# Gathering an expert's two rows as one row of 8 KB, pick by pick, in a decoder block on eight cores

## The chip, the cores and the metric

The kernel runs on all 8 cores of one Trainium2 chip. Each core has five engines with instruction streams of their own (PE or TensorE for matrix multiplies, DVE or VectorE, ACT or ScalarE, POOL or GpSimd, SP or SyncE) and 16 transfer engines (DMA) between the chip's memory and the core's on-chip memory. The metric is the device time of the slowest core in microseconds (us), the median over runs.

## What is computed

One decoder layer for 256 tokens of width 1024: a combined input projection, a short convolution beside an attention over 8 heads, an output projection with a residual, and then an expert layer, in which each token picks for each of 8 heads the best 16 of 16384 experts. An expert is one row of `peer_down` and one row of `peer_up`, 1024 float32 (4 KB) each. All is float32. The part that the change touches:

```python
qry = (xc @ w_query).reshape(PEER_CHUNK, PEER_HEADS, PEER_DKEY)
s1 = jnp.einsum("chd,hnd->chn", qry[..., :half], sub_keys1)
s2 = jnp.einsum("chd,hnd->chn", qry[..., half:], sub_keys2)
v1, i1 = lax.top_k(s1, PEER_TOPK)
v2, i2 = lax.top_k(s2, PEER_TOPK)
cand = (v1[..., :, None] + v2[..., None, :]).reshape(...)
cidx = (i1[..., :, None] * PEER_NKEYS + i2[..., None, :]).reshape(...)
top_s, pos = lax.top_k(cand, PEER_TOPK)
eidx = jnp.take_along_axis(cidx, pos, axis=-1)
g = jax.nn.softmax(top_s, axis=-1)
u = expert_down[eidx]
act = jax.nn.gelu(jnp.einsum("chkd,cd->chk", u, xc), approximate=False)
vv = expert_up[eidx]
return jnp.einsum("chk,chkd->cd", g * act, vv)
```

The result is added to the stream and normed once more. The picks depend on the data, so no row can be read before its selection is done.

## The kernel before

**Tiling.** Each core owns 32 tokens (`OWN`). In the expert layer the 128 partitions hold 32 tokens times 4 groups of heads (`GROUPS`), and two rounds (`ROUNDS`, r = 0 and 1) cover the 8 heads. So one instruction gathers, for one round and one pick j of 16 (`TOPK`), 128 rows of 4 KB, 512 KB in all: `indirect_dma_start` at L281, with the row numbers in a column of the tile `expert`. There are 2 rounds x 2 tables x 16 picks = 64 gathers on each core.

**The ring.** `ring` is a buffer of 20 slots (`RING`), each 4 KB on each of 128 partitions. First SyncE streams 48 weight units of 512 KB through it (L231), in the order in which the stages use them; then GpSimd's gathers go through the same slots. Gather number g goes to slot g mod 20, and GpSimd waits until the slot's former content is used: by a weight stage (`unit_used`), by the dot of a down row (`dot_ready`), or by the matmuls of an up row (`up_used`). Every engine works through its own list in the order written; semaphores tie the lists together.

**Order of the expert layer.** TensorE makes the queries of round 0 and 1 from the last 16 weight units and scores the keys; ScalarE copies queries and scores out (L365 to L369). VectorE selects (the function `best_keys` at L499 to L511 and `best_pairs` at L516 to L525, each pick list in two halves of 8, then L537): round 0, then round 1. Each half that is ready lets GpSimd issue gathers. GpSimd issues in the order down rows of round 0, up rows of round 0, down rows of round 1, up rows of round 1. After both selections VectorE runs the 16 dots of round 0 (L548: row times x, with the sum in `dots`), ScalarE bends the 16 sums at once (gelu, L380), VectorE multiplies with the gates (L551) and lays the weights out as small matrices (`spread`, L554), and TensorE multiplies each pick's spread with the up rows, 8 matmul instructions for a pick (L575, called with `end_ps`), adding up in one bank. Then the same for round 1. The closing norm (L383, L560 to L563, L761) and the store of the result (L255) end the kernel. L57 is the end of the block.

Of the kernel before, what the change touches and what calls it, by code (L numbers as in the profile page):

```python
# [30 lines left out]
GATHERS = 2 * ROUNDS * TOPK  # L31
# [16 lines left out]
def gather_at(r, table, j):  # L48

    return UNITS + (2 * r + table) * TOPK + j  # L50


def block_kernel(nc, all_T, residual, stream, keys, columns, hidden, gains, down, up, out):
# [3 lines left out]
    with ctx:  # L57
# [77 lines left out]
        dots = sb("dots", [P, ROUNDS, TOPK])  # L135
        gelu = sb("gelu", [P, ROUNDS, TOPK])
        weights = sb("weights", [P, ROUNDS, TOPK])
        spread = sb("spread", [P, ROUNDS, TOPK, OWN])
# [44 lines left out]
        gathered = [sem(f"gathered{s}") for s in range(RING)]  # L183
# [31 lines left out]
        def wait_gather(eng, g):  # L215

            eng.wait_ge(gathered[g % RING], 16 * ((g - UNITS) // RING + 1))
# [40 lines left out]
        @block.gpsimd  # L258
        def _(pool):

            pool.iota(distance[:, :], [[1, P]], base=P, channel_multiplier=-1).then_inc(iota_ready, 1)
            pool.iota(iota[:, :], [[1, TOPK]], base=0, channel_multiplier=0).then_inc(iota_ready, 1)
            for n in range(SPLIT0, QB0):
                if low_by_pool(n):
                    low(pool, n, lo_by_pool)
            for r in range(ROUNDS):
                for table, rows in enumerate((down, up)):
                    for j in range(TOPK):
                        if table == 0 and j % EARLY == 0:
                            pool.wait_ge(experts_ready, 2 * r + j // EARLY + 1)  # L270
                        g = gather_at(r, table, j)
                        before = g - RING
                        if before < UNITS:

                            pool.wait_ge(unit_used, before + 1)
                        else:

                            r0, table0, j0 = ((before - UNITS) // (2 * TOPK), (before - UNITS) // TOPK % 2,
                                              (before - UNITS) % TOPK)
                            pool.wait_ge(up_used if table0 else dot_ready, r0 * TOPK + j0 + 1)  # L280
                        pool.indirect_dma_start(  # L281
                            ring[:, g % RING, :], None, rows,
                            bass.IndirectOffsetOnAxis(ap=expert[:, r, j:j + 1], axis=0)
                        ).then_inc(gathered[g % RING], 16)

        @block.scalar
        def _(act):
# [73 lines left out]
            act.wait_ge(ffn_rstd_ready, 1)  # L361
            for r in range(ROUNDS):
# [10 lines left out]
            for r in range(ROUNDS):  # L373
                act.wait_ge(peak_ready, r + 1)
                act.activation(gates[:, r, :], best[:, r, :], ACT.Exp, bias=neg_peak[:, r:r + 1],
                               accum_out=gate_sum[:, r:r + 1]).then_inc(gates_ready, 1)
            act.preload_act_table(ACT.Gelu)
            for r in range(ROUNDS):
# [3 lines left out]
            act.wait_ge(up_used, ROUNDS * TOPK)  # L382
# [5 lines left out]
        def _(dve):  # L388
# [139 lines left out]
            for r in range(ROUNDS):  # L528
# [10 lines left out]
            dve.wait_ge(gates_ready, ROUNDS)  # L539
            link(dve.reciprocal(gate_inv, gate_sum))  # L540
            dve.wait_ge(wide_ready, 1)
            for r in range(ROUNDS):
                for j in range(TOPK):

                    g = gather_at(r, 0, j)
                    wait_gather(dve, g)
                    row = ring[:, g % RING, :]
                    dve.scalar_tensor_tensor(row, row, 1.0, x_wide[:, :, :].rearrange("p c n -> p (c n)"),  # L548
                                             ALU.mult, ALU.mult, accum_out=dots[:, r, j:j + 1]).then_inc(dot_ready, 1)
                dve.wait_ge(gelu_ready, r + 1)  # L550
                link(dve.scalar_tensor_tensor(weights[:, r, :], gates[:, r, :], gate_inv[:, r:r + 1], gelu[:, r, :],  # L551
                                              ALU.mult, ALU.mult))

                dve.tensor_tensor(spread[:, r], sel.unsqueeze(1).to_broadcast([P, TOPK, OWN]),  # L554
                                  weights[:, r, :].unsqueeze(2).to_broadcast([P, TOPK, OWN]),
                                  ALU.mult).then_inc(spread_ready, 1)

# [8 lines left out]
        def _(pe):  # L566
# [186 lines left out]
            for r in range(ROUNDS):  # L753
                pe.wait_ge(spread_ready, r + 1)
                for j in range(TOPK):
                    g = gather_at(r, 1, j)
                    wait_gather(pe, g)
                    quarters(spread[:, r, j, :], ring[:, g % RING, :], end_ps, False,
                             r == ROUNDS - 1 and j == TOPK - 1).then_inc(up_used, 1)
# [70 lines left out]
```

## Time and profile before

| | |
|---|---|
| median of 3 runs | 209.01 us (208.94 to 209.89) |
| profiled execution, span of its slowest core | 205.3 us |
| spans of the 8 cores in it | 199.8 to 205.3 us |
| TensorE busy (matmul) | 102.7 us, 50% |
| VectorE busy | 82.3 us, 40% |
| GpSimd busy | 80.6 us, 39% |
| ScalarE busy | 33.3 us, 16% |
| bytes moved by the core's transfers | 61.31 MB, mean 299 GB/s |

The profile is one execution, seen on the slowest of its eight cores, here core 4. The span goes from the first to the last instruction. The page cuts it into 40 slices of 5.13 us and gives the busy share of each engine in a slice in tenths; the chain of waits follows the work that ended last back to the start; windows give the busy time of each engine in a stretch, with the granted TensorE clock (1.00 is 2.4 GHz, 0.50 is 1.2 GHz) and the share in which the 16 transfer engines were busy. Times within the trace are from the start of the span.

### The profile page before, as it was taken

How to read it: one execution, taken by the hardware profiler on the slowest of the kernel's cores; microseconds unless marked ns; L12 is line 12 of the kernel's file. 1: busy time of each engine (PE TensorE's matmuls, PEld its weight loads, DVE VectorE, ACT ScalarE, POOL GpSimd, SP SyncE). 2: the span in 40 equal slices, each digit the busy share in tenths (PEclk: the TensorE clock that was granted, in tenths of full speed). 3: DMA queues.
4: the chain of work that ended last, by engine and by line, in shares of the span. 5: the costliest groups of instructions: out<-in, count | busy, mean ns of one | idle time of the engine just before them, and what ended most of it. 6: DMA issues, size and time to landing. Idle time of an engine off the chain costs nothing.

```text
span 205.3 us, 2060 instructions; the slowest of 8 cores (199.8 to 205.3 us)
## 1 busy us (share of the span) xinstructions
PE 102.7 (50%) x810; PEld 48.0 (23%) x810; DVE 82.3 (40%) x192; ACT 33.3 (16%) x56; POOL 80.6 (39%) x73
## 2 busy tenths in 40 slices
PE   0069999999884877654000007356500000664682
PEld 0049988743432213112000002011000000110110
DVE  1178544003073002946989990000159777100001
ACT  2186453124211202031030000000000000200001
POOL 1003134000000000077788887777777888600000
PEclk9999999999997555785555557955555555555555
DMA  3999999999999999999999999999999999999610
GB/s 58 277 318 331 358 322 334 338 339 322 284 323 338 358 294 300 355 280 285 291 339 315 320 334 307 321 301 349 305 328 344 335 337 320 331 330 310 241 45 26
DMA packets 17202, 61.31 MB, mean 299 GB/s; under 512 B 2052, under 2 KB 2308, under 8 KB 17192
## 3 DMA queue, kind: packets, MB, share of 16 engines
q0 software_dynamic: 9216, 33.56, 50.6%
q1 hardware_dynamic: 7832, 27.60, 41.6%
q8 instruction: 6, 0.10, 0.2%
q14 instruction: 4, 0.03, 0.1%
q10 hardware_dynamic: 144, 0.01, 0.1%
HBM read 61.04 MB, written 0.13 MB: 298 GB/s over the span
## 4 chain that ended last, share of the span: by engine, by line
DMA 26%; POOL 25%; PE 22%; issue 20%; DVE 2%; ACT 1%; POOLq 1%; SPq 0%; DVEq 0%
POOL ring L281 25%; DMA ring<-in_up,expert 21%; DMA ring<-in_stream 5%; PE psum L575 4%; PE psum L590 3%; PE psum L649 2%; PE psum L630 2%; PE psum L632 2%; PE psum L631 2%; PE psum L598 1%; PE psum L600 1%; PE psum L599 1%; POOLq L57 1%; PE psum L619 1%; PE psum L665 1%
## 5 line engine op out<-in xcount | busy, mean ns | idle before, releaser
L575 PE MATMUL psum<-ring,spread 128*32 128x256 f32 x256 | 32.0, 602 | 74.4 <-DVE spread L554 57.2
L281 POOL DMA_INDIRECT ring<-in_down,expert x32 | 32.5, 1015 | 60.6 <-DVE expert L525 51.2
L548 DVE SCALAR_TENSOR_TENSOR ring<-ring,x_wide 128x1024 f32<-128x1024 f32 x32 | 38.0, 1222 | 31.2 <-DMA ring<-in_down,expert 30.9
L281 POOL DMA_INDIRECT ring<-in_up,expert x32 | 40.4, 1264 | 9.7 <-issue 9.4
L575 PEld LDWEIGHTS psum<-ring,spread 128*32 128x32 f32 x256 | 6.8, 139 | 99.4 <-DVE spread L554 58.8
L225 POOL TENSOR_TENSOR lo<-ring,hi 128x1024 fp32r<-128x1024 f32 x3 | 7.2, 2397 | 27.4 <-ACT hi L301 27.4
L575 PE MATMUL psum<-ring,ffn_T 128*32 128x256 f32 x128 | 14.9, 575 | 5.6 <-DMA ring<-in_stream 5.0
L590 PE MATMUL psum<-h_T,ring 128*128 128x256 f32 x16 | 6.0, 556 | 12.2 <-DMA ring<-in_stream 12.2
L380 ACT ACTIVATE gelu<-dots,stats 128x16 f32<-128x16 f32 x2 | 0.6, 308 | 69.3 <-DVE ring L548 69.3
L560 DVE TENSOR_TENSOR x_att<-psum,gain_wide 128x256 f32<-128x256 f32 x1 | 0.4, 425 | 25.9 <-ACT ffn_squares L383 25.9
L301 ACT ACTIVATE hi<-ring 128x1024 fp32r<-128x1024 f32 x7 | 7.4, 1057 | 5.8 <-PE psum L600 4.5
L499 DVE MAX8 top<-scores 128x8 f32<-128x128 f32 x4 | 1.0, 285 | 17.9 <-ACT scores L369 17.9
L649 PE MATMUL psum<-ring,h_T 128*64 128x512 f32 x32 | 8.0, 607 | 0.0
L590 PEld LDWEIGHTS psum<-h_T,ring 128*128 128x128 f32 x16 | 4.6, 295 | 13.2 <-DMA ring<-in_stream 12.2
L575 PEld LDWEIGHTS psum<-ring,ffn_T 128*32 128x32 f32 x128 | 4.0, 144 | 15.2 <-DMA ring<-in_stream 13.1
L598 PE MATMUL psum<-h_hi,hi 128*128 128x256 f32 x24 | 7.0, 291 | 0.0
L435 DVE TENSOR_REDUCE stats<-psum 128x2 f32<-128x512 f32 x1 | 0.7, 692 | 15.4 <-PE psum L669 15.4
L600 PE MATMUL psum<-h_hi,lo 128*128 128x256 f32 x24 | 6.8, 283 | 0.0
L599 PE MATMUL psum<-h_lo,hi 128*128 128x256 f32 x24 | 6.8, 283 | 0.0
L630 PE MATMUL psum<-hi,h_hi 128*128 128x512 f32 x16 | 6.3, 397 | 0.0
L632 PE MATMUL psum<-hi,h_lo 128*128 128x512 f32 x16 | 6.2, 390 | 0.0
L631 PE MATMUL psum<-lo,h_hi 128*128 128x512 f32 x16 | 6.2, 389 | 0.0
(149 smaller groups left out, 137.1 us busy)
## 6 DMA issues: line engine op xcount, KB each, us to landing
ring<-in_stream SPq DMA_DIRECT2D x48, 512.0 KB, 18.1
x_T<-in_all_T SPq DMA_DIRECT2D x2, 512.0 KB, 8.6
squares_keys<-in_keys SPq DMA_DIRECT2D x2, 512.0 KB, 18.2
ring<-in_down,expert POOLq DMA_INDIRECT x32, 13.1
ring<-in_up,expert POOLq DMA_INDIRECT x32, 16.3
x_own<-in_residual SPq DMA_DIRECT2D x1, 128.0 KB, 18.1
out_x<-x_att SPq DMA_DIRECT2D x1, 128.0 KB, 1.7
mask<-in_hidden SPq DMA_DIRECT2D x1, 64.0 KB, 12.5
```

Of the source, the lines that this page charges most:

```text
L281: pool.indirect_dma_start(ring[:, g % RING, :], None, rows, bass.IndirectOffsetOnAxis(ap=expert[:, r, j:j + 1], axis=0)).then_inc(gathered ...
L301: act.activation(hi[:, n % SPLITS, :], ring[:, n % RING, :], ACT.Copy).then_inc(hi_ready, 1)
L548: dve.scalar_tensor_tensor(row, row, 1.0, x_wide[:, :, :].rearrange("p c n -> p (c n)"), ALU.mult, ALU.mult, accum_out=dots[:, r, j:j + 1] ...
L575: done = pe.matmul(target[c * OWN:(c + 1) * OWN, :], left, rows[:, c * QUARTER:(c + 1) * QUARTER], start=start, stop=stop)
L590: done = pe.matmul(target, ring[:, n % RING, k * P:(k + 1) * P], h_T[:, k, :], start=(k == 0), stop=(k == KC - 1))
L598: pe.matmul(target, hi[:, n % SPLITS, part], h_hi[:, k, :], start=(k == 0), stop=False)
L599: pe.matmul(target, hi[:, n % SPLITS, part], h_lo[:, k, :], start=False, stop=False)
L600: done = pe.matmul(target, lo[:, n % SPLITS, part], h_hi[:, k, :], start=False, stop=(k == KC - 1))
L630: pe.matmul(target, h_hi[:, k, part], hi[:, n % SPLITS, cols_], start=(k == 0), stop=False)
L631: pe.matmul(target, h_hi[:, k, part], lo[:, n % SPLITS, cols_], start=False, stop=False)
L632: done = pe.matmul(target, h_lo[:, k, part], hi[:, n % SPLITS, cols_], start=False, stop=(k == KC - 1))
L649: done = pe.matmul(ch_ps[i * NEAR:(i + 1) * NEAR, :], h_T[:, k, 0:NEAR], ring[:, n % RING, i * HALF_D:(i + 1) * HALF_D], start=(k == 0), s ...
```

## The change

The two tables become one, `experts`, whose row n is the down row and then the up row of expert n (8 KB). The ring's 20 slots are used as 10 pairs (`PAIRS`). One gather brings both rows of a pick into a pair, and the pair is free again when the matmuls of the pick are done. That holds for picks 0 to 29 of 32 (`WHOLE`); the last two picks (`APART`) are gathered by halves, the two down rows ahead of pick 29 and the two up rows at the very end, with row numbers 2n and 2n + 1 in `expert_apart`. So there are 30 gathers of 1 MB and 4 of 512 KB.

Each pick now runs by itself (`take`, `bend`): dot on VectorE, gelu of one column on ScalarE, `spread` on VectorE by the gelu and by the gate's share (`shares`, made once a round), 8 matmuls on TensorE. The first two picks (`LEAD`) are taken between the selections of round 0 and round 1, and ScalarE changes its function table between gelu and exponential there. The dots run in the order 0 to 28, 30, 31, 29 (`DOT_ORDER`), the matmuls in the order 0 to 31.

```diff
+def step_of(p):
+    return p if p < DOWN_STEP else p + 1
+def pair_of(step):
+    return (UNITS // 2 + step) % PAIRS
...
-            for r in range(ROUNDS):
-                for table, rows in enumerate((down, up)):
-                    for j in range(TOPK):
-                        if table == 0 and j % EARLY == 0:
-                            pool.wait_ge(experts_ready, 2 * r + j // EARLY + 1)
...
-                        pool.indirect_dma_start(
-                            ring[:, g % RING, :], None, rows,
...
+            def claim(step):
+                if step < PAIRS:
+                    pool.wait_ge(unit_used, UNITS - RING + 2 * step + 2)
+                else:
+                    pool.wait_ge(up_used, step - PAIRS + 1)
...
+            for p in range(WHOLE):
+                if p % EARLY == 0:
+                    pool.wait_ge(experts_ready, p // EARLY + 1)
...
+                claim(step_of(p))
+                pair = pair_of(step_of(p))
+                pool.indirect_dma_start(
+                    ring[:, 2 * pair:2 * pair + 2, :].rearrange("p h d -> p (h d)"), None, experts,
+                    bass.IndirectOffsetOnAxis(ap=expert[:, p // TOPK, p % TOPK:p % TOPK + 1], axis=0)
+                ).then_inc(gathered[pair], 16)
...
+            def bend(i):
+                p = DOT_ORDER[i]
+                act.wait_ge(dot_ready, i + 1)
+                act.activation(gelu[:, p:p + 1], dots[:, p:p + 1], ACT.Gelu, scale=ffn_rstd).then_inc(gelu_ready, 1)
...
-            for r in range(ROUNDS):
-                act.wait_ge(dot_ready, (r + 1) * TOPK)
-                act.activation(gelu[:, r, :], dots[:, r, :], ACT.Gelu, scale=ffn_rstd).then_inc(gelu_ready, 1)
+            for i in range(LEAD, PICKS):
+                bend(i)
...
+            def take(i):
+                p = DOT_ORDER[i]
+                if p < WHOLE:
+                    wait_whole(dve, p)
+                else:
+                    dve.wait_ge(down_landed[p - WHOLE], 16)
+                row = down_row(p)
+                dve.scalar_tensor_tensor(row, row, 1.0, x_wide[:, :, :].rearrange("p c n -> p (c n)"),
+                                         ALU.mult, ALU.mult, accum_out=dots[:, p:p + 1]).then_inc(dot_ready, 1)
+                dve.wait_ge(gelu_ready, i + 1)
+                dve.tensor_scalar(spread[:, p, :], sel, gelu[:, p:p + 1], shares[:, p // TOPK, p % TOPK:p % TOPK + 1],
+                                  ALU.mult, ALU.mult).then_inc(spread_ready, 1)
...
+            for p in range(PICKS):
+                pe.wait_ge(spread_ready, DOT_ORDER.index(p) + 1)
...
+                quarters(spread[:, p, :], up_row(p), end_ps, False, p == PICKS - 1).then_inc(up_used, 1)
```

What stands in a row on GpSimd after its early work, before (L281 is the gather; 128x1024 float32 are 512 KB):

```order
L281 DMA ring<-in_down,expert 128x1024 x16
L281 DMA ring<-in_up,expert 128x1024 x16
L281 DMA ring<-in_down,expert 128x1024 x16
L281 DMA ring<-in_up,expert 128x1024 x16
```

and now (L309 is the gather of whole rows, L303 and L315 those of the halves):

```order
L309 DMA ring<-in_experts,expert 128x2048 x29
L303 DMA ring<-in_experts,expert_apart 128x1024 x2
L309 DMA ring<-in_experts,expert 128x2048
L315 DMA ring<-in_experts,expert_apart 128x1024 x2
```

The up rows of a pick now come with its down row, and only those of the last two picks come behind.

VectorE from the end of the second selection on, before (L525 and L537 end it, L548 are the dots):

```order
L525 SCALAR_TENSOR_TENSOR expert<-picked 128x8
L537 TENSOR_SCALAR stats<-best 128x1
L540 RECIPROCAL stats<-stats 128x2
L548 SCALAR_TENSOR_TENSOR ring,dots<-ring,x_wide 128x1024 x16
L551 SCALAR_TENSOR_TENSOR weights<-gates,stats,gelu 128x16
L554 TENSOR_TENSOR spread<-same,weights 128x512
```

and now, from the end of the first selection (L582) to the beginning of the second (L544; L596 are the dots, L599 the spreads):

```order
L582 TENSOR_SCALAR stats<-best 128x1
L586 RECIPROCAL stats<-stats 128x1
L587 TENSOR_SCALAR shares<-gates,stats 128x16
L596 SCALAR_TENSOR_TENSOR ring,dots<-ring,x_wide 128x1024
L599 TENSOR_SCALAR spread<-same,gelu,shares 128x32
L596 SCALAR_TENSOR_TENSOR ring,dots<-ring,x_wide 128x1024
L599 TENSOR_SCALAR spread<-same,gelu,shares 128x32
L544 MAX top<-scores 128x8 x2
```

Two picks moved ahead of the second selection, and a spread now follows each dot. The other 30 picks follow the second selection as the same two rows in turn.

ScalarE after its copy of x (L416), now (L398 are the gates, L409 to L413 the copies of the second query and its scores, L404 the gelus):

```order
L416 ACTIVATE x_wide<-psum 128x1024
L398 ACTIVATE gates,stats<-best,stats 128x16
L418 ACT_TABLE_LOAD
L409 ACTIVATE query_sb<-psum,stats 128x256
L411 ACTIVATE query_T<-psum 128x256
L413 ACTIVATE scores<-psum 128x256
L404 ACTIVATE gelu<-dots,stats 128x1 x2
L421 ACT_TABLE_LOAD
L398 ACTIVATE gates,stats<-best,stats 128x16
L423 ACT_TABLE_LOAD
L404 ACTIVATE gelu<-dots,stats 128x1 x30
```

Before, the gates stood behind the scores of the second round; now those of round 0 and a table load stand ahead of the second query's copy.

## Rows read from the trace of the kernel before

**Rows 1.** The page: span, transfers in 40 slices, the two big queues.
```profile
span 205.3 us, 2060 instructions; the slowest of 8 cores (199.8 to 205.3 us)
...
PE 102.7 (50%) x810; PEld 48.0 (23%) x810; DVE 82.3 (40%) x192; ACT 33.3 (16%) x56; POOL 80.6 (39%) x73
...
DMA  3999999999999999999999999999999999999610
...
DMA packets 17202, 61.31 MB, mean 299 GB/s; under 512 B 2052, under 2 KB 2308, under 8 KB 17192
...
q0 software_dynamic: 9216, 33.56, 50.6%
q1 hardware_dynamic: 7832, 27.60, 41.6%
```

**Rows 2.** Windows: stretch, length, busy by engine, clock, share, GB/s.
```profile
15.00:87.00 72.00, 61.99 (x503) 36.32 (x501) 25.14 (x61) 20.07 (x33) 7.29 (x4) 0.87 1.00 328
...
87.00:93.00 6.00, 3.64 (x42) 1.57 (x42) 2.70 (x11) 1.88 (x3) 4.76 (x5) 0.78 0.91 277
93.00:99.00 6.00, 1.65 (x14) 0.55 (x5) 4.82 (x24) 0.67 (x3) 4.50 (x5) 0.50 0.98 294
99.00:105.00 6.00, 0.00 (x0) 0.00 (x0) 5.19 (x19) 1.68 (x3) 4.48 (x6) 0.50 1.00 305
105.00:117.00 12.00, 0.00 (x0) 0.00 (x0) 12.00 (x21) 0.00 (x0) 10.48 (x6) 0.50 1.00 323
...
178.00:188.00 10.00, 5.87 (x48) 1.21 (x48) 0.00 (x0) 0.00 (x0) 0.94 (x1) 0.50 1.00 326
188.00:192.00 4.00, 1.71 (x16) 0.20 (x8) 0.00 (x0) 0.00 (x0) 0.00 (x0) 0.50 0.89 303
192.00:196.00 4.00, 3.22 (x24) 0.60 (x24) 0.00 (x0) 0.00 (x0) 0.00 (x0) 0.50 0.45 179
196.00:200.00 4.00, 3.30 (x32) 0.64 (x29) 0.00 (x0) 0.00 (x0) 0.00 (x0) 0.50 0.08 33
```

**Rows 3.** The chain that ended last: start, length, what; two late pieces.
```profile
178.05 21.87 DMA ring<-in_up,expert
...
199.97 1.13 PE psum L575 x8
```

**Rows 4.** L281 in three short windows: durations (ns), starts, time to landing.
```profile
L281 POOL DMA_INDIRECT ring<-in_down,expert x1: 941/941/941, 88.3 to 88.3; - x1
...
DMA to landing us min/median/max: 7.0/7.0/7.0
...
L281 POOL DMA_INDIRECT ring<-in_down,expert x1: 941/941/941, 90.8 to 90.8; - x1
...
DMA to landing us min/median/max: 7.7/7.7/7.7
...
L281 POOL DMA_INDIRECT ring<-in_up,expert x1: 1983/1983/1983, 119.8 to 119.8; - x1
...
DMA to landing us min/median/max: 8.8/8.8/8.8
```

**Rows 5.** Timeline: start, length, engine, line, operation, and idle time before it.
```profile
93.98 0.49 DVE L499 MAX8 top<-scores 128x8 f32<-128x128 f32 x2 [4.04 <-ACT scores L369]
...
102.89 0.15 DVE L537 TENSOR_SCALAR stats<-best 128x1 f32<-128x1 f32 x1
...
173.12 1.23 DVE L548 SCALAR_TENSOR_TENSOR ring<-ring,x_wide 128x1024 f32<-128x1024 f32 x1 [0.77 <-DMA ring<-in_down,expert]
...
174.39 0.31 ACT L380 ACTIVATE gelu<-dots,stats 128x16 f32<-128x16 f32 x1 [51.93 <-DVE ring L548]
174.72 1.28 ACT L381 ACT_TABLE_LOAD   x1
174.73 0.23 DVE L551 SCALAR_TENSOR_TENSOR weights<-gates,stats,gelu 128x16 f32<-128x16 f32 x1 [0.38 <-ACT gelu L380]
...
193.73 2.29 PE L575 MATMUL psum<-ring,spread 128*32 128x256 f32 x16 [0.17 <-DMA ring<-in_up,expert]
```

More of the change, by code:

```diff
@@ L45, in lows, with block_kernel @@
     return sum(low_by_pool(m) == by_pool for m in range(SPLIT0, n + 1))
-def gather_at(r, table, j):
-    return UNITS + (2 * r + table) * TOPK + j
-def block_kernel(nc, all_T, residual, stream, keys, columns, hidden, gains, down, up, out):
+def step_of(p):
+    return p if p < DOWN_STEP else p + 1
+def pair_of(step):
+    return (UNITS // 2 + step) % PAIRS
+def block_kernel(nc, all_T, residual, stream, keys, columns, hidden, gains, experts, out):
     f32, f32r, u32, i32 = mybir.dt.float32, mybir.dt.float32r, mybir.dt.uint32, mybir.dt.int32
@@ L134, in block_kernel @@
         gates = sb("gates", [P, ROUNDS, TOPK])
[L135 to L138, printed above, removed]
+        expert_apart = sb("expert_apart", [P, 2, APART], u32)
+        dots = sb("dots", [P, PICKS])
+        gelu = sb("gelu", [P, PICKS])
+        shares = sb("shares", [P, ROUNDS, TOPK])
+        spread = sb("spread", [P, PICKS, OWN])
         end_squares, result = ffn_squares, x_att
@@ L537, in _, with share_gates @@
                 dve.tensor_scalar(neg_peak[:, r:r + 1], best[:, r, 0:1], -1.0, None, ALU.mult).then_inc(peak_ready, 1)
-            dve.wait_ge(gates_ready, ROUNDS)
-            link(dve.reciprocal(gate_inv, gate_sum))
-            dve.wait_ge(wide_ready, 1)
[L542 to L556, printed above, removed]
+            def share_gates(r):
+                dve.wait_ge(gates_ready, r + 1)
+                link(dve.reciprocal(gate_inv[:, r:r + 1], gate_sum[:, r:r + 1]))
+                link(dve.tensor_scalar(shares[:, r, :], gates[:, r, :], gate_inv[:, r:r + 1], None, ALU.mult))
@@ new lines, in _ @@
+            select(0)
+            share_gates(0)
+            dve.wait_ge(wide_ready, 1)
+            for i in range(LEAD):
+                take(i)
+            select(1)
+            dve.wait_ge(experts_ready, 2 * ROUNDS)
+            for h in range(2):
+                done = dve.tensor_scalar(expert_apart[:, h, :], expert[:, ROUNDS - 1, TOPK - APART:TOPK], 2.0, float(h),
+                                         ALU.mult, ALU.add)
+            done.then_inc(apart_ready, 1)
+            share_gates(1)
@@ L559, in _ @@
+            for i in range(LEAD, PICKS):
+                take(i)
             dve.wait_ge(end_squared, 1)
@@ L752, in _ @@
             pe.matmul(end_ps, ident, x_mixed[:, :], start=True, stop=False)
[L753 to L759, printed above, removed]
+            for p in range(PICKS):
+                pe.wait_ge(spread_ready, DOT_ORDER.index(p) + 1)
+                if p < WHOLE:
+                    wait_whole(pe, p)
+                else:
+                    pe.wait_ge(up_landed[p - WHOLE], 16)
+                quarters(spread[:, p, :], up_row(p), end_ps, False, p == PICKS - 1).then_inc(up_used, 1)
             pe.wait_ge(end_squared, 1)
```

68 lines of the change are left out of this document (46 added, 22 removed).

## The prediction

> **What bounds the kernel now.** I read the page first. The transfers of the core are busy in nearly every slice from the second to the 37th, while the two busiest engines, TensorE and VectorE, stand at 50% and 40% of the span; no engine is near the bound. The two big queues carry 33.56 MB (the gathers) in 50.6% of the span and 27.60 MB (the weight stream) in 41.6% [rows 1]. 50.6% of 205.3 us is 103.9 us, so gathers move at 323 GB/s; 41.6% is 85.4 us, also 323 GB/s. Random 4 KB rows are as fast as a sequential stream, and the kernel is a row of bytes that has to pass.
>
> The windows show where that row has gaps [rows 2]. The stream runs at share 1.00 and 328 GB/s from 15 to 87. Then come the gathers: 277, 294 and 305 GB/s in three windows of 6 us, with shares 0.91, 0.98 and 1.00, and 323 after that. And at the end the share falls slowly, from 0.89 over 0.45 to 0.08: some of the 16 transfer engines still work when others have finished. The chain of waits ends there. The last gather is issued at 178.05 and lands 21.87 us later, at 199.92; its matmuls take 1.13, and the closing norm and the store end the span [rows 3]. So three stretches can give or cost time: the start of the gathers (87 to 105), their common rate, and the end (188 to 203).
>
> **The total of bytes: no change.** Before: 64 gathers of 128 rows of 4 KB. After: 30 gathers of 8 KB rows and 4 of 4 KB rows, again 33.55 MB. At an unchanged rate this part keeps its 103.9 us. Bounds for the rate: the stream and the gathers agree at 323 [rows 1], which speaks for a shared limit that row length does not touch; I take no change. The page "HBM Reference" of the Trainium skill gives, under Specifications, about 358 GB/s for each core when both cores of a pair stream; 323 is 90% of that, so by the page there is little for longer rows to win. The page "DMA: Bandwidth & Descriptors", under Rules for kernel authors, asks for at least 1 MiB in one transfer, and this change goes from 512 KB to 1 MB; the rows show that the 512 KB transfers overlap so well that such a fixed cost is already covered.
>
> **The start of the gathers: -0.7 us.** GpSimd issues a 512 KB gather in 0.94 us plus 0.3; with 8 KB rows the same instruction brings double the bytes, so the queues are deep sooner. What is lost to idle transfer engines is 6 x 0.09 + 6 x 0.02 = 0.7 us; what is lost against the 323 of later is 18 - (277+294+305) x 6 / 323 = 1.7 us [rows 2]. Bounds 0 and 1.7. I take the idle part, 0.7, since a deeper queue surely fills idle engines but need not speed up busy ones.
>
> **Two dots ahead of the second selection: 0.** The second gather of before is issued at 88.3 and lands 7.0 later, at 95.3; with it 1 MB has landed. The fourth is issued at 90.8 and lands 7.7 later, at 98.5 [rows 4]. So the first pair is there at about 95.3, the second at 98.5 at the latest. The second selection could start at 93.98 and ended at 103.04 (102.89 + 0.15), 9.1 us [rows 5]. A pick costs VectorE: dot 1.23, 0.04 to ScalarE, gelu 0.31, 0.03 back, the spread (between the 0.15 and 0.23 of the small rows; I take 0.2), 0.03: 1.84 us [rows 5]. The second pick ends at 98.5 + 1.84 = 100.3, the selection at 109.4, and the gate shares at 110.3 (an estimate of 0.9 for activation, reciprocal and multiply, each 0.2 to 0.3 like the small rows, with their hand-overs). ScalarE's gate activation and table load now stand ahead of its copy of the second query; 0.3 + 1.28 [rows 5] put the scores at 95.6 at the latest, still before the second pick ends, and are hidden by it.
>
> Queued behind the waiting VectorE are the spreads, and behind them TensorE's matmuls and then GpSimd, which may refill a pair only when it is used. At 113.4 (third pick done: 110.3 + 1.84 + 1.1 matmul) twelve pairs have been asked for, 12.6 MB. From 88 to 113.4 some 300 GB/s pass, 7.6 MB, so 5 MB or 15 us of work remain. Before, the queue was thinner than that: the gather issued at 119.8 landed after 8.8 us [rows 4] with the share at 1.00. So nothing runs dry. Then VectorE has 1.84 us a pick against 3.25 us in which 1 MB arrives (1.05 MB / 323), and catches up after six to seven picks, near 121. TensorE's 8 matmuls for a pick take 1.15 at a granted clock of 0.50, the lower of its two levels [rows 2, 5], also below 3.25. From there to the end the transfers bind again.
>
> **The lag of the slowest transfer engines: -1.5 us.** In the last 12 us the busy shares add up to 4 x (0.89 + 0.45 + 0.08) = 5.7 us [rows 2]. Had all 16 engines ended together, that would be at 193.7 instead of 199.9: the lag is worth 6.2 us. If it grows with the bytes, it stays: 0. If it grows with the number of rows that an engine takes up, it shrinks with them, from 64 x 128 = 8192 to 34 x 128 = 4352, or to 53%: 2.9 us less. No row of before tells these apart, and I take the middle, 1.5. The Trainium skill (DMA: Bandwidth & Descriptors, Latency and other measured facts) says that two of the sixteen engines are usually slower and guesses, without certainty, at the descriptor rings of GpSimd's transfers; by that the 2.9 would be the value. The share of 0.08 at the end, about one engine of 16, agrees with few slow engines, not with the cause.
>
> **The end: +1.5 us.** Before, all dots are done by 174.4 and after the last landing only 8 matmuls (1.1) follow. Now the last whole pair must run dot, gelu, spread, and then matmuls for picks 29, 30 and 31, 24 in all. The order of bytes at the end is pair 28, two down rows, pair 29, two up rows. If the last engine keeps its pace of some 1.25 us for 512 KB (16 matmuls in 2.29 us follow the landings there [rows 5]), counted back from 199.9: pair 28 at 192.4, the down rows at 193.7 and 194.9, pair 29 at 197.4. VectorE needs 1.84 for each of 28, 30, 31, so it is free at 197.9; dot and spread of 29 end at 199.7, and 24 matmuls (3 x 1.145) at 203.1, against 201.1 before: +2.0. If all engines end together, at 1.62 us for 512 KB, pair 29 comes 3.2 before the end, VectorE is free, and the matmuls end 1.84 + 3.4 after it, 2.1 after the last landing against 1.2: +0.9. Bounds 0.9 and 2.0, and I take 1.5 because the lag is cut only in part. ScalarE's last table load (1.28) lies beside those matmuls.
>
> **Sum.** -0.7 - 1.5 + 1.5 = -0.7 on a span of 205.3, so 204.6. The median of the runs shown is 209.01, 3.7 above the profiled span; I keep this 3.7: **208.3 us**.
>
> **Rivals.**
>
> - Fewer rows help fully. The slow start goes altogether (-1.7) and the lag follows the rows (-2.9), with +0.9 at the end: -3.7, 205.3 us. For it: the gathers are the only phase with a long ragged end. Against it: the share was already 0.98 to 1.00 in two of the three slow windows, so it was not idleness alone. Chance 0.28.
> - The closing chain alone is what changes (the slower side). Nothing comes back at the start or from the lag, and the last pair's dot, gelu, spread and 24 matmuls stand behind the last landings: +2.0, 211.0 us. It decides as soon as start and lag together return less than 1.0 us. For it: equal rates for stream and gathers say that packets are not what costs. Chance 0.22.
> - The change does not do what it says: an 8 KB row may travel as two packets of 4 KB. Then the lag stays (0), the start still gains by deeper queues (-0.7), the end costs 2.0: +1.3, 210.3 us. The count of packets would tell. Chance 0.10.
> - The ring runs dry behind the second selection. It takes a second pair that lands some 10 us later than 98.5, or engines that are far ahead of the others; each us of it is a us at the end, and I price it at 3: 211.3 us. Against it: 5 MB in the queue. Chance 0.05.
>
> **How the numbers follow.** The forecast has a chance of 0.35, with about 0.24 within 0.5% (208.0 to 210.1 us, what a measurement of this kernel can tell from no change) and 0.11 below it. The first rival is faster (0.28). The second and third lie mostly above 210.1, 0.26 of their 0.32, with 0.06 within. The fourth is slower. Together: faster 0.39, same 0.30, slower 0.31. The range goes from the first rival to the second, each with half a microsecond: 204.8 to 211.5. It leaves out an overall change in rate.
>
> **What would show it.** Packets of the software queue down to about 4,350 plus completions, if rows travel whole. Windows after the first gather: share above 0.91 and over 277 GB/s in the first 6 us if the start gains. The last windows of transfers: a shorter fall from 1.00 to 0 if the lag shrinks. VectorE: two dots before the second selection, that selection from about 100 to 109, then dots 1.84 apart until about 121 and after that 3.2 apart, each waiting for a transfer. At the end 24 matmuls in a row behind the last spread. I am wrong in the main if the rate between 120 and 185 is off 323 by over 2%, since each per cent there is 1 us.

## The result: 200.9 us, and the profile after

| | before | changed |
|---|---|---|
| median of 4 runs | 208.97 us (208.35 to 209.89) | 200.86 us (200.53 to 201.79) |
| ratio | | 0.960, 95% interval 0.955 to 0.965 |
| profiled span of the slowest core | 205.3 us | 198.5 us |
| forecast | | 208.3 us, range 204.8 to 211.5 |

The changed kernel is 4.0% faster. The measured time lies 4 us below the low end of the range, below even the rival in which fewer rows help fully (205.3). Now and then a single run comes out over 1.5% longer than the fastest of its kernel on that chip; the times, ranges and ratios below leave such runs out.

The spans differ by 6.8 us and the medians by 8.1: the 3.7 us that I kept as the distance between span and median is 2.4 now, so 1.3 us of my miss lie in that constant. In every single execution on record with both figures, the time is 1.8 us above the span of its slowest core for the kernel before (in the later groups of runs) and 2.1 to 2.2 us for the changed kernel. So some 1.9 of the 3.7 was most likely no fixed distance: the profile before shows an execution faster than the median.

The page of the changed kernel answers to [rows 1]:

```profile
span 198.5 us, 2127 instructions; the slowest of 8 cores (194.2 to 198.5 us)
...
PE 102.7 (52%) x810; PEld 47.2 (24%) x810; DVE 93.0 (47%) x225; ACT 44.6 (22%) x88; POOL 48.0 (24%) x43
...
DMA  5999999999999999949999999999999999999940
...
q0 software_dynamic: 4896, 33.56, 50.2%
q1 hardware_dynamic: 7832, 27.60, 42.2%
```

The queue of the gathers holds 4896 packets in place of 9216, with the same 33.56 MB: rows of 8 KB do travel whole, so the rival that the change does not do what it says is out. 50.2% of 198.5 us is 99.6 us, 4.3 less than before.

Windows of the changed kernel (columns as in [rows 2]; core 1, its slowest):

```profile
87.00:93.00 6.00, 1.47 (x19) 0.49 (x18) 3.73 (x16) 2.66 (x5) 4.39 (x5) 0.97 0.66 199
93.00:99.00 6.00, 3.83 (x28) 1.47 (x28) 2.64 (x4) 1.06 (x3) 4.92 (x5) 0.50 0.97 277
99.00:105.00 6.00, 1.08 (x8) 0.20 (x8) 5.39 (x28) 1.58 (x2) 3.89 (x4) 0.50 0.98 311
105.00:117.00 12.00, 3.24 (x24) 0.60 (x24) 9.94 (x30) 2.86 (x7) 2.11 (x3) 0.50 0.98 337
117.00:123.00 6.00, 3.52 (x28) 0.80 (x32) 4.58 (x10) 0.88 (x3) 3.50 (x4) 0.50 1.00 351
...
123.00:148.00 25.00, 9.01 (x72) 1.61 (x64) 12.85 (x24) 2.36 (x8) 10.57 (x9) 0.50 0.99 342
...
188.00:189.00 1.00, 0.00 (x0) 0.00 (x0) 0.12 (x1) 0.00 (x0) 0.00 (x0) 0.50 0.99 299
189.00:190.00 1.00, 0.00 (x0) 0.00 (x0) 0.41 (x1) 0.00 (x0) 0.00 (x0) 0.50 0.91 299
190.00:191.00 1.00, 0.00 (x0) 0.00 (x0) 0.82 (x2) 0.14 (x1) 0.00 (x0) 0.50 0.59 238
191.00:192.00 1.00, 0.46 (x8) 0.23 (x12) 0.30 (x1) 0.98 (x2) 0.00 (x0) 0.50 0.16 66
192.00:193.00 1.00, 1.00 (x16) 0.54 (x12) 0.00 (x0) 0.45 (x1) 0.00 (x0) 0.50 0.00 0
```

Two things are to be seen. In the middle the share is 0.99, nearly the 1.00 of before, but the rate is 342 GB/s and not 326: transfer engines that are as busy move more. And the end falls from 0.99 to nothing in 4 us, where it took 12.

The long window 105 to 185 on other cores, before (cores 0, 3, 4 and 7, in this order):

```profile
105.00:185.00 80.00, 24.39 (x180) 7.84 (x184) 44.60 (x85) 3.58 (x6) 57.94 (x49) 0.58 0.96 309
105.00:185.00 80.00, 20.87 (x184) 7.46 (x184) 46.70 (x90) 3.59 (x6) 52.95 (x49) 0.55 0.97 318
105.00:185.00 80.00, 21.23 (x176) 4.78 (x176) 38.69 (x66) 1.90 (x3) 59.07 (x50) 0.54 1.00 326
105.00:185.00 80.00, 22.91 (x200) 6.18 (x200) 38.92 (x66) 1.90 (x3) 50.59 (x49) 0.54 0.99 328
```

and after (cores 0, 1 and 3):

```profile
105.00:185.00 80.00, 29.04 (x216) 5.43 (x216) 47.74 (x101) 9.63 (x30) 28.97 (x22) 0.50 0.99 341
105.00:185.00 80.00, 29.03 (x216) 5.43 (x216) 47.61 (x100) 9.64 (x30) 27.05 (x22) 0.50 0.99 340
105.00:185.00 80.00, 29.18 (x216) 5.42 (x216) 46.32 (x89) 9.82 (x30) 29.46 (x22) 0.50 0.99 339
```

Before, the cores differ (309 to 332 GB/s over all eight, mean 324.5); after, all eight lie between 339 and 341. A part of the spread before is idle time: cores 0 and 3 stand at shares of 0.96 and 0.97. The other part is not, as core 4 is at 1.00 with 326.

**Where the 6.8 us of the spans went.** This compares the slowest core before (4) with the slowest after (1). The last landing moved from 199.9 to about 192.0, 7.9 us. The rate gives 3.4 of it: 340 against 326 GB/s over 80 us are 1.1 MB, or 3.4 us at 326. The ragged end gives 4.9: before, 5.7 busy microseconds lay in the last 11.9, a lag of 6.2; now 0.99 + 0.91 + 0.59 + 0.16 = 2.65 lie in the last 4.0, a lag of 1.3. The start gives nothing on these two cores: between 87 and 105 the changed kernel moves 4.7 MB against 5.3, but its stream stood 0.5 MB further at 87: what the windows from 87 on move sums to 34.3 MB before (5.25 + 26.1 + 2.2 + 0.8) and 33.8 MB after (4.7 + 27.2 + 1.8 + 0.1), with equal totals. The closing chain takes back 1.2 to 1.3: from the last landing to the last matmul it was 1.2 us and is now 2.4 (192.0 to 194.4). The terms add up to 8.3, 0.4 more than the 7.9 found, which is about what such windows resolve.

**The same over all eight cores.** The slowest core before was an extreme one. By windows of half a microsecond from 180 on, the lag (last landing, less the time at which all 16 transfer engines would have ended together) is 1.8 to 5.9 us on the cores before, mean 3.9, and 1.1 to 2.0 after, mean 1.6. The mean last landing moves from 197.4 to 190.2, 7.2 us. Of that the rate from 105 to 185 gives 3.7 (324.5 to 339.5 GB/s), the lag 2.3, and the start 1.1: from 87 to 105 the eight cores move 280 GB/s on average before and 300 after, at shares of 0.93 and 0.92. After the change the cores differ mainly in that start (263 to 340 GB/s), and the slowest one has the lowest rate there.

The timeline of the changed kernel around the second selection and at the end (columns as in [rows 5]):

```profile
94.67 1.23 DVE L596 SCALAR_TENSOR_TENSOR ring<-ring,x_wide 128x1024 f32<-128x1024 f32 x1 [3.16 <-DMA ring<-in_experts,expert]
...
98.04 1.23 DVE L596 SCALAR_TENSOR_TENSOR ring<-ring,x_wide 128x1024 f32<-128x1024 f32 x1 [1.33 <-DMA ring<-in_experts,expert]
...
109.82 1.23 DVE L596 SCALAR_TENSOR_TENSOR ring<-ring,x_wide 128x1024 f32<-128x1024 f32 x1
111.63 1.22 DVE L596 SCALAR_TENSOR_TENSOR ring<-ring,x_wide 128x1024 f32<-128x1024 f32 x1
113.16 0.94 POOL L309 DMA_INDIRECT ring<-in_experts,expert  x1 [9.46 <-PE psum L633]
...
123.33 1.23 DVE L596 SCALAR_TENSOR_TENSOR ring<-ring,x_wide 128x1024 f32<-128x1024 f32 x1 [0.66 <-DMA ring<-in_experts,expert]
...
189.59 1.22 DVE L596 SCALAR_TENSOR_TENSOR ring<-ring,x_wide 128x1024 f32<-128x1024 f32 x1 [1.47 <-DMA ring<-in_experts,expert]
190.86 0.29 ACT L404 ACTIVATE gelu<-dots,stats 128x1 f32<-128x1 f32 x1 [3.08 <-DVE ring L596]
191.19 0.30 DVE L599 TENSOR_SCALAR spread<-same,gelu,shares 128x32 f32<-128x32 f32 x1 [0.36 <-ACT gelu L404]
191.54 2.79 PE L633 MATMUL psum<-ring,spread 128*32 128x256 f32 x24 [6.38 <-DVE spread L599]
```

### The profile page after: what moved, and what is told of

Its sections match the earlier page's. It is cut to its first block, busy times and chain, and to the rows that moved or that the text cites. A ratio compares the mean times of both kernels' runs of the same rounds, so it can differ in the third digit from the quotient of the medians.

```text
span 198.5 us, 2127 instructions; the slowest of 8 cores (194.2 to 198.5 us)
## 1 busy us (share of the span) xinstructions
PE 102.7 (52%) x810; PEld 47.2 (24%) x810; DVE 93.0 (47%) x225; ACT 44.6 (22%) x88; POOL 48.0 (24%) x43
## 3 DMA queue, kind: packets, MB, share of 16 engines
q0 software_dynamic: 4896, 33.56, 50.2%
## 4 chain that ended last, share of the span: by engine, by line
DMA 54%; PE 18%; issue 16%; POOL 6%; DVE 3%; ACT 1%; SPq 0%; POOLq 0%; DVEq 0%
DMA ring<-in_experts,expert 40%; DMA ring<-in_stream 14%; POOL ring L309 5%; PE psum L633 4%; PE psum L648 3%; PE psum L688 2%; DVE ring L596 2%; PE psum L690 2%; PE psum L689 2%; PE psum L657 1%; PE psum L658 1%; PE psum L656 1%; POOL ring L303 1%; DVE spread L599 1%; PE psum L677 1%
## 5 line engine op out<-in xcount | busy, mean ns | idle before, releaser
L633 PE MATMUL psum<-ring,spread 128*32 128x256 f32 x256 | 34.1, 634 | 63.9 <-DVE spread L599 63.9
L309 POOL DMA_INDIRECT ring<-in_experts,expert x30 | 35.9, 1198 | 88.7 <-DVE expert L570 53.7
L596 DVE SCALAR_TENSOR_TENSOR ring<-ring,x_wide 128x1024 f32<-128x1024 f32 x32 | 39.2, 1224 | 28.4 <-DMA ring<-in_experts,expert 27.9
L404 ACT ACTIVATE gelu<-dots,stats 128x1 f32<-128x1 f32 x32 | 9.4, 294 | 75.1 <-DVE ring L596 75.1
L599 DVE TENSOR_SCALAR spread<-same,gelu,shares 128x32 f32<-128x32 f32 x32 | 11.5, 359 | 11.6 <-ACT gelu L404 11.6
L633 PE MATMUL psum<-ring,ffn_T 128*32 128x256 f32 x128 | 13.0, 523 | 7.5 <-DMA ring<-in_stream 7.2
L648 PE MATMUL psum<-h_T,ring 128*128 128x256 f32 x16 | 5.2, 494 | 11.2 <-DMA ring<-in_stream 11.2
L544 DVE MAX8 top<-scores 128x8 f32<-128x128 f32 x4 | 1.0, 284 | 14.1 <-ACT scores L413 14.1
L633 PE MATMUL psum<-ring,gained 128*32 128x256 f32 x64 | 5.6, 448 | 3.6 <-DMA ring<-in_stream 3.1
L648 PEld LDWEIGHTS psum<-h_T,ring 128*128 128x128 f32 x16 | 4.0, 260 | 11.9 <-DMA ring<-in_stream 11.2
```

What stands on the lines that cost most here:

```text
L309: pool.indirect_dma_start(ring[:, 2 * pair:2 * pair + 2, :].rearrange("p h d -> p (h d)"), None, experts, bass.IndirectOffsetOnAxis(ap=exp ...
L404: act.activation(gelu[:, p:p + 1], dots[:, p:p + 1], ACT.Gelu, scale=ffn_rstd).then_inc(gelu_ready, 1)
L599: dve.tensor_scalar(spread[:, p, :], sel, gelu[:, p:p + 1], shares[:, p // TOPK, p % TOPK:p % TOPK + 1], ALU.mult, ALU.mult).then_inc(spre ...
L633: done = pe.matmul(target[c * OWN:(c + 1) * OWN, :], left, rows[:, c * QUARTER:(c + 1) * QUARTER], start=start, stop=stop)
L648: done = pe.matmul(target, ring[:, n % RING, k * P:(k + 1) * P], h_T[:, k, :], start=(k == 0), stop=(k == KC - 1))
```

## The experiments

Theory A: the length of the gathered rows sets the rate and the ragged end. Its rival B: the order pick by pick, with release by pairs, made the gain. Later two finer rivals for why length counts: L, the places in memory (scattered 4 KB reads are slow, whoever issues them), and K, a cost for each row that a transfer engine takes up from GpSimd's queue. And G: GpSimd is less busy beside the transfers. The runs were made in several groups, each group on one chip and beside its own runs of the kernel before, so a time is read against those beside it, and each ratio is to them.

### 1. The changed kernel with 4 KB rows

```diff
-                pool.indirect_dma_start(ring[:, 2 * pair:2 * pair + 2, :]..., None, experts, ... expert ...)
+                for h in range(2):
+                    pool.indirect_dma_start(ring[:, 2 * pair + h, :], None, halves, ... expert_half[..., h:h + 1] ...)
```

> The changed kernel in everything but the length of a row: each whole pick is fetched by two gathers of 4 KB rows (row numbers 2n and 2n + 1), from the same table, into the same pair. Theory A (row length, or the number of packets, sets the rate and the lag): the gathers fall back to about 323 GB/s and the last transfers again end raggedly over some 10 us, so the time comes to 207 to 211 us. Theory B (the order pick by pick and the release by pairs made the gain): 201 to 202 us, with the rate at about 342 GB/s.

Measured: 208.2 us (207.3 and 209.1), beside 208.3 for the kernel before (207.1 to 208.8). The whole gain is gone, with the new order, the pairs and the leading picks all in place. From 105 to 185 the eight cores move 302 to 333 GB/s, mean 325, as before. Windows of its slowest core, 1:

```profile
120.00:140.00 20.00, 6.65 (x52) 1.36 (x56) 16.66 (x49) 3.74 (x10) 9.02 (x7) 0.50 0.81 258
140.00:160.00 20.00, 10.66 (x80) 1.86 (x76) 13.41 (x28) 2.65 (x9) 16.78 (x12) 0.50 0.91 291
160.00:180.00 20.00, 6.49 (x48) 1.21 (x48) 11.02 (x20) 1.90 (x7) 16.15 (x15) 0.50 0.98 323
180.00:200.00 20.00, 5.41 (x40) 1.01 (x40) 11.32 (x22) 2.48 (x9) 8.58 (x8) 0.50 0.94 332
```

The share of 0.81 shows engines without work on this core, with only 7 gather instructions in 20 us. GpSimd waits there for TensorE to free a pair (14.7 us in four waits, over the whole kernel), and VectorE for rows to land. I read it so: a pair is refilled only when its last row has landed and is used, so late rows hold back the work of the transfer engines that are ahead. No run tests this reading.

### 2. The kernel before with 8 KB rows

```diff
-                        pool.indirect_dma_start(ring[:, g % RING, :], None, rows, ...).then_inc(gathered[g % RING], 16)
+                        if j % 2:
+                            pool.indirect_dma_start(ring[:, g % RING - 1:g % RING + 1, :]..., None, rows, ...).then_inc(gathered[g % RING], 16)
```

> The kernel of before with its order of work, but each two gathers of 4 KB rows are one gather of 8 KB rows into two neighbouring slots (the tables hold each row twice, so half of the dots and sums use a wrong row; bytes and instructions of the engines stay). Theory A (row length): the gathers move at about 342 GB/s, the ragged end of about 10 us goes, 199.5 to 202 us. Theory B (order of the work): 207 to 210 us, as before.

Measured: 200.61 us (200.53 to 200.69), ratio 0.961 (0.959 to 0.964). The old order with long rows has the whole gain. Window of its slowest core, 0:

```profile
120.00:180.00 60.00, 19.39 (x176) 6.82 (x176) 25.76 (x46) 1.90 (x3) 20.42 (x17) 0.53 0.99 343
```

All eight cores move 338 to 342 GB/s from 105 to 185. Runs 1 and 2 settle A against B: order and pairs are only what makes 8 KB rows possible with right data. In both the number of gathers changes together with the length of a row.

### 3 and 4. 8 KB rows for the weight stream

```diff
-                sp.dma_start(ring[:, n % RING, :], stream[n]).then_inc(loaded[n % RING], 16)
+                sp.dma_start(ring[:, n % RING:n % RING + 2, :]..., stream[n // 2]).then_inc(loaded[n % RING], 16)
```

On the changed kernel:

> The changed kernel, with the weight stream also in 8 KB rows: two units of 512 KB lie side by side and are loaded by one transfer of 1 MB on SyncE's queue. Theory A1 (every transfer wins by longer rows): the stream rises from 326 to about 342 GB/s, 27.6 MB take 4 us less, 196 to 198 us. Theory A2 (only gathers issued by GpSimd win): the stream keeps 326 GB/s and the start is coarser, 200.5 to 203 us.

On the kernel before:

> The kernel of before with the weight stream alone in 8 KB rows, gathers unchanged at 4 KB. Theory A1 (longer rows help any transfer): 204 to 206 us, by the stream alone. Theory A2 (gathers only): 208.5 to 211 us. In both the gathers stay at about 323 GB/s with their ragged end.

Measured: 202.51 us, ratio 0.970 (0.964 to 0.975), and 211.9 us, ratio 1.012 (0.994 to 1.029), beside 208.3. Neither is faster than its kernel with the stream at 4 KB, as far as the times tell. Windows of the first (core 6):

```profile
15.00:87.00 72.00, 60.57 (x496) 37.43 (x494) 22.84 (x56) 20.34 (x33) 7.18 (x3) 0.88 0.99 332
87.00:105.00 18.00, 7.54 (x72) 2.74 (x68) 11.10 (x42) 5.82 (x10) 12.39 (x12) 0.69 0.76 237
```

On this core the stream moves 332 GB/s, against 326 on the slowest core of the changed kernel, but the hand-over to the gathers loses it again (share 0.76; the slowest core of the changed kernel has 0.87 there). Over the eight cores the stream gains less: four move 332 to 334 GB/s, the other four stay at 326 to 328 with shares of 0.96 to 0.98; the mean is 330 against 328. On the kernel before it is the same picture, and there the hand-over falls from 280 to 255 GB/s as a mean; its time comes out above both forecasts. So a stream of 4 KB rows wins at most 2% by longer rows, where the gathers win over 4%, which led to the next runs.

### 5. 4 KB rows in a row, and 16 KB rows

In the kernel before, the gather's row numbers count up:

```diff
-                            bass.IndirectOffsetOnAxis(ap=expert[:, r, j:j + 1], axis=0)
+                            bass.IndirectOffsetOnAxis(ap=in_a_row[:, g - UNITS:g - UNITS + 1], axis=0)
```

> The kernel of before with gathers of 4 KB rows, but the row numbers count up: each gather reads 128 neighbouring rows, the next gather the next 128 (the picks are still computed and waited for, but not used, so the expert layer works on other rows). Theory L (random places in memory make short rows slow): rate and end become those of 8 KB rows, about 341 GB/s and no ragged end, 199 to 202 us. Theory K (each row taken up by a transfer engine on GpSimd's queue costs, wherever it lies): 207 to 211 us with the ragged end, as before.

Measured: 202.57 us (201.45 to 204.26), ratio 0.981 (0.970 to 0.992), beside 207.0. With 9216 packets in the gathers' queue (8192 rows of 4 KB and 64 gathers), as before, most of the gain is there, which K does not allow. But L does not hold whole either: the time lies above its 199 to 202 us, and the rate from 105 to 185 is 326 to 339 GB/s, mean 334.5, where it had forecast that of 8 KB rows.

16 KB rows in the old order (every fourth pick gathers four slots):

> The order of before, with one gather of 16 KB rows in place of four of 4 KB (two neighbouring experts' rows; the sums then use wrong rows). Bytes and the engines' work stay but for one small VectorE instruction in each half selection. Theory A, cost for each row taken up: half of the remaining cost goes too, the rate rises from 341 towards 348 GB/s, but 2 MB pieces are coarser, 198.5 to 201 us. If 8 KB is already the plateau: rate 341, 200.5 to 203 us.

Measured: 200.36 us (199.28 to 201.29), ratio 0.968 (0.960 to 0.977), on the chip of the run above, so 2.2 us faster than rows of 4 KB in a row. Its slowest core, 5:

```profile
120.00:180.00 60.00, 17.83 (x160) 6.83 (x160) 24.93 (x44) 1.90 (x3) 9.05 (x9) 0.52 1.00 344
```

344 against 343 GB/s in run 2 (over all cores 342 to 346 against 340 to 343), and no clear gain in time: beyond 8 KB at most 1% of the rate is left.

### 6. Scattered 4 KB rows, singly and in touching pairs

In both the row numbers come from a formula. The pairs differ from the control by this:

```diff
-            h = scatter(c) & 16383;                      row = h
+            h = scatter(c >> 1) & 8191;                  row = 2 * h + (c & 1)
```

where c is 128 x the gather's number + the partition (the formula stands here in short; it is a multiplication and an exclusive or).

> The kernel of before, 4 KB rows, but the row numbers come from a formula that scatters them over the tables in place of the picks (the expert layer then works on other rows). It is the control of the next run. Theory L (what counts is whether neighbouring rows of a gather touch in memory) and theory K (what counts is each row that an engine takes up) both expect the time of before, 206.5 to 210 us, and a ragged end of some 10 us.

> As the scattered control, but partitions 2i and 2i + 1 read rows 2n and 2n + 1, so that each two neighbouring 4 KB rows of a gather touch in memory; still 64 gathers and 8192 rows of 4 KB. Theory L (places in memory): most of what 8 KB rows gave, 201 to 204 us, rate 333 to 341 GB/s. Theory K (number of rows): 206.5 to 210 us, as the control.

Measured: 206.62 us (205.38 to 207.69), ratio 0.993 (0.989 to 0.998), for the control, and 203.34 us (202.57 to 205.41), ratio 0.986 (0.975 to 0.997), for the pairs, beside 207.9. The control is near the kernel before; why it is 1.3 us faster than real picks stays open. The pairs still have 9216 packets for 8192 rows and 64 gathers, and win 3.3 us of medians by their places alone (the ranges just touch, at 205.4). On the same chip two variants of the changed kernel (runs 7 and 8) need 201.3 to 201.5. So of some 5 us between the control and 8 KB rows, about 3 are places in memory and 2 come with the longer row itself.

The places act mainly on the end and hardly on the rate. Theory L had forecast 333 to 341 GB/s for the pairs, and that did not come. Slowest cores of control and pairs (both core 2):

```profile
105.00:185.00 80.00, 26.02 (x176) 7.85 (x176) 39.62 (x68) 2.27 (x4) 58.06 (x51) 0.54 1.00 326
105.00:185.00 80.00, 28.39 (x192) 8.66 (x192) 40.81 (x73) 3.58 (x6) 60.80 (x51) 0.56 1.00 327
```

The means over the eight cores, with the range of the cores in brackets (lag as in the section on the result, good to about 0.3 us):

| gathered rows | GB/s, 87 to 105 | GB/s, 105 to 185 | lag, us |
|---|---|---|---|
| 4 KB, the picks (before) | 280 | 324.5 (309 to 332) | 3.9 (1.8 to 5.9) |
| 4 KB, scattered (control) | 266 | 327 (321 to 330) | 3.4 (1.9 to 4.4) |
| 4 KB, touching in pairs | 282 | 330 (322 to 334) | 1.0 (0.6 to 1.6) |
| 4 KB, in a row (run 5) | 275 | 334.5 (326 to 339) | 1.4 (1.0 to 1.7) |
| 8 KB, the old order (run 2) | 298 | 340 (338 to 342) | 1.3 (0.8 to 2.4) |
| 8 KB, the changed kernel | 300 | 339.5 (339 to 341) | 1.6 (1.1 to 2.0) |

The lag goes as soon as neighbouring rows touch, with as many packets as before. The rate rises by 1% with touching pairs, by 2% with all rows in a row, and by 4% with 8 KB rows. So neither L nor K explains both.

The last windows of the slowest core, control (core 2):

```profile
192.00:210.00 18.00, 7.06 (x50) 1.70 (x50) 0.94 (x3) 0.74 (x3) 0.00 (x0) 0.59 0.23 87
```

pairs (core 2):

```profile
192.00:210.00 18.00, 4.15 (x30) 1.10 (x26) 0.94 (x3) 0.74 (x3) 0.00 (x0) 0.70 0.14 52
```

and rows in a row, of run 5 (core 5):

```profile
192.00:210.00 18.00, 3.92 (x30) 1.10 (x26) 0.94 (x3) 0.74 (x3) 0.00 (x0) 0.71 0.10 39
```

The work left after 192 shrinks in this order; in the changed kernel it is 0.02, the store of the result.

### 7. A GpSimd as busy as before

Four small instructions behind each 8 KB gather:

```diff
+                for i in range(4):
+                    pool.iota(distance_in_group[:, :], [[1, P]], base=p, channel_multiplier=0).then_inc(filled, 1)
+                    pool.wait_ge(filled, 4 * p + i + 1)
```

> The changed kernel with four extra instructions on GpSimd behind each gather of 8 KB rows (they fill a tile that is no longer used), so that GpSimd is about as busy as before. Theories L and K: 200.5 to 202 us, 341 GB/s. Theory G (the gain came from a GpSimd that is less busy beside the transfers): 204 to 209 us.

Measured: 201.25 us (201.05 to 202.29), ratio 0.974 (0.967 to 0.981). Core 0 of it:

```profile
120.00:180.00 60.00, 22.10 (x168) 4.02 (x160) 32.13 (x60) 5.89 (x20) 45.20 (x102) 0.50 0.99 342
```

The same window of the kernel before, core 4:

```profile
120.00:180.00 60.00, 18.11 (x156) 4.30 (x160) 23.69 (x40) 1.90 (x3) 46.20 (x43) 0.56 1.00 326
```

GpSimd is busy for 45.2 of 60 us, as before (46.2), and the rate is 342. G falls.

### 8. The parts that I had costed: the picks apart and the leading picks

Without the last two picks by halves (`WHOLE = PICKS`, the two extra groups of gathers removed):

> The changed kernel without the last two picks by halves: 32 gathers of 8 KB rows, dots and matmuls in the order 0 to 31. The working of the prediction gives for the end, from the last landing: dot, gelu, spread 1.9 us and 8 matmuls 1.1, where the changed kernel has some 2.4 from its last landing to the last matmul; so 0.5 to 1 us slower than the changed kernel, 201.4 to 202 us. If the chain of the halves (dot of pick 29 and 24 matmuls) is what ends last, both are equal: 200.9 us.

Measured: 201.32 us (200.95 to 201.85), ratio 0.974 (0.970 to 0.979). The changed kernel was not timed on that chip, so the times (its own was 200.86) cannot tell. The trace can: on the slowest core, 0, the last pair lands at 191.84 and the last matmul ends at 194.94, 3.1 us later, where the changed kernel needs 2.4. So the halves shorten the closing chain by 0.7 us, as worked out.

Without leading picks (`LEAD = 0`):

> The changed kernel with no pick ahead of the second selection. By the prediction's working 5 MB are still queued when the third pick is done; without the two early picks the first refill waits until the selection is done (about 104) and one pick more, at 107 or so, and refills go on 1.84 us apart, with 10 pairs asked for, of which 5 are still to come: nothing runs dry, 200.5 to 201.3 us, equal to the changed kernel. If the two early picks are needed: 202 to 204 us and a dip in the transfers near 115 to 125.

Measured: 201.47 us (201.03 to 202.25), ratio 0.973 (0.967 to 0.978). It stands 0.2 us from run 7, which has them, on the same chip. The transfers stay at shares of 0.98 and more on every core between 105 and 125, so nothing runs dry without them. They cost nothing and bring nothing that can be told from noise.

### 9. Do places still matter at 8 KB, and a last try on the stream

> The changed kernel once more, unaltered, as the reference for the two other kernels on the same chip: 200.5 to 201.5 us.

> The order of before with gathers of 8 KB rows, and row numbers that count up, so that neighbouring rows touch as well (wrong rows for the picks). If the rest between 4 KB rows that touch (202.6 us) and scattered 8 KB rows (200.6 us) is the number of rows, and places in memory no longer matter at 8 KB: 200.3 to 201 us, 341 GB/s. If places still matter at 8 KB: below 200 us, with over 345 GB/s.

> The changed kernel, with weight units 8 to 31 loaded two at a time in 8 KB rows and the first 8 and the last 16 units left at 4 KB, so that neither the start nor the hand-over to the gathers becomes coarser. The stream of 8 KB rows moved at 332 in place of 326 GB/s, and 12.6 MB at that rate save 0.7 us: 200.2 us against 200.9, if the coarser pieces in the middle cost nothing; 201 us or more if they do.

Run 2 with row numbers that count up, and the changed kernel with weight units 8 to 31 loaded by twos:

```diff
+                if n in TWINS:
+                    sp.dma_start(ring[:, n % RING:n % RING + 2, :]..., stream[n:n + 2]..., ...).then_inc(loaded[n % RING], 16)
```

Measured, all on one chip, the kernel before at 209.0: the changed kernel 202.23 us (201.86 to 202.68), ratio 0.967 (0.963 to 0.971), 1.4 us more than in its first four runs; 8 KB rows in a row 201.58 us, ratio 0.965; the twins 202.02 us (200.33 to 202.74), ratio 0.964 (0.958 to 0.970). 8 KB rows in a row run at

```profile
120.00:180.00 60.00, 19.66 (x176) 6.69 (x176) 23.62 (x42) 1.90 (x3) 18.25 (x17) 0.52 1.00 344
```

on their slowest core, 4. That is 1% more than scattered 8 KB rows (over all cores 344 to 346 against 340 to 343 in run 2), and 0.65 us of medians. It lies between the two forecasts: at 8 KB places still matter, but little. (Its order is the old one; runs 1 and 2 show that this doesn't matter to the rate.) The twins are equal to the changed kernel within their spread, and their stream between 15 and 87 us moved 326 GB/s, no more than in the changed kernel; no version was found that beats it clearly.

## Why the prediction was wrong, point by point

- **What bounds the kernel: right.** The transfers bind in both kernels, and all of the gain is in how fast and how evenly they pass.
- **The rate of the gathers: this step failed.** "I take no change", because stream and gathers agreed at 323 GB/s. It was 340 to 342, worth 3.4 us on the slowest cores and 3.7 as a mean. I read one number as one limit. The agreement held for the slowest core only: before, the stream moves 325 to 328 GB/s on every core, but the gathers 309 to 332, partly with idle engines. Why the two rates nearly agree was not tested. What the runs show is that scattered 4 KB rows are held down by something that 8 KB rows escape and 4 KB rows that touch escape in part (1 to 2% of 4%). "It leaves out an overall change in rate", I wrote of the range, and that is where the result fell; the sign of being wrong in the main that I had named, a rate over 2% off 323, came. The specification of 358 GB/s in the Trainium skill (HBM Reference, Specifications) left 10% of room; I used it as an argument for none, and the trace now stands at 340, 95% of it.
- **The lag of the slowest engines: this step failed too.** Taken -1.5, bounds 0 and -2.9, by a lag that goes with the number of rows. On the slowest cores it measured -4.9, outside the bounds; as a mean over the eight cores -2.3, inside them, but by luck, since the mechanism was another. The touching pairs (run 6) keep all 8192 rows and have a lag of 1.0 us against 3.4. The guess in the Trainium skill (DMA: Bandwidth & Descriptors, Latency and other measured facts) that the descriptor rings slow some engines is not borne out as the main cause here. Touching pairs and rows in a row come from the same queue with the same 9216 packets, and their lag is that of 8 KB rows; which of the 16 engines were the slow ones was not read.
- **The start: -0.7 taken, by idle engines that a deeper queue fills.** This mechanism is not found: the mean share from 87 to 105 is 0.93 before and 0.92 after. On the slowest cores nothing is gained; as a mean over the cores 1.1 us is, by a higher rate of engines as busy as before. Why the first 15 us of gathers are slow stays open.
- **The end: +1.5 taken, +1.2 to +1.3 found,** by the chain as worked out: dot at once on the landing at 189.57, spread done at 191.5, 24 matmuls until 194.37. The spread took 0.30 to 0.45 and not 0.2, the matmuls 2.83 and not 3.4.
- **Two dots ahead of the second selection: right.** The two dots start at 94.7 and 98.0, as their pairs land (95.3 and 98.5 predicted), third pick at 109.8 (110.3), first refill after it at 113.2 (113.4), picks 1.80 apart (1.84), caught up at 123.3 (121). The transfers stayed at 0.98 to 1.00; the rival of a ring that runs dry did not come. Run 8 adds that the two dots are not needed for it. In run 1, with 4 KB rows, the same ring did run dry on one core, at share 0.81; I had priced that risk with rows that land evenly.
- **The rivals.** The one in which fewer rows help fully was nearest, 4.4 us too high; it lacked the rate. The closing chain alone, the slower side, priced the chain at 2.0 where it measured 1.2 to 1.3, and nothing stood against it where some 8 us came back. The one in which an 8 KB row travels as two packets falls by the count of packets.
- **From span to median: 3.7 kept, 2.4 found,** as told with the result.

## What to carry to other kernels

Where scattered rows are gathered and the transfers bind, lay out in one row what is fetched for one index: 4 KB rows to 8 KB gave 4% here, 16 KB gave no more that can be told, and a sequential stream gained 2% at most and lost it in coarser pieces. Read rate and share on every core, not on the slowest alone, and read how the busy share falls at the end. Here a spread between cores and a long fall went together with a rate that longer rows could still raise, and an equal rate of stream and gathers on one core did not prove a common limit. A share of 1.00 says that engines are busy, not that they move what they could: 326 GB/s at 1.00 before, 340 at 0.99 after.

## What the runs showed that I had not expected

- Gathers of 4 KB rows from the same queue, with as many instructions: 206.6 us scattered, 203.3 us when each two neighbouring rows touch, beside 201.3 to 201.5 for 8 KB rows on that chip.
- With scattered 4 KB rows the eight cores run between 309 and 332 GB/s and end raggedly; with 8 KB rows all at 339 to 341. Rate and ragged end have different causes: rows that touch take the end away, and most of the rate comes only with the longer row.
- Open: whether the last 2 us between touching 4 KB rows and 8 KB rows, mostly rate, are the number of rows or the number of gathers, which halve together in every run here; and what in the memory makes scattered 4 KB rows slow, which no view shows.
